# Fold behind the B gate, twelve stores in flight, a new launch order, and layer 1's bf16 copies split over its first two passes

## What was changed

Pass 0: `fold(0)` moves behind gate B, the second taps and the second gate B on all engines and in the load order, and `norm_sums` is issued inside the second taps. SyncE stores the fold's products, and a pass's second group of saved weights, after the y shuffle. Twelve stores may be in flight instead of four. The launch: x's first half goes out first, all from SyncE's queue, then the vectors, the second half, and the lags; the constants and the memory wait for weight 3; weight 0 waits for the first quarter of x's first half. Bands are built in other places. Layer 1: its mixer and output weights (chunks under `C_UP`) are stored in bf16 in its first pass (n = 1) and read in bf16 from n = 3 on; its up and down weights are still read in f32 in n = 1 and n = 3, and stored in n = 3.

```diff
--- before.py
+++ after.py
@@ -34,6 +34,9 @@
 NT = (NG + GC - 1) // GC
 BD = (2, 4, 6)
 BP = (7, 9)
+NST = 12
+BANDS_AT = ({(0, 3): (0,), (1, 0): (1, 2), (1, 1): (3,), (1, 2): (4,), (1, 3): (5, 6)},
+            {(0, 2): (0,), (0, 3): (1,), (1, 0): (2,), (1, 1): (3,), (1, 2): (4,), (1, 3): (5, 6)})
 RING = 10
 SLOT = 2048
 NLAG = NM * PH
@@ -129,7 +132,7 @@
 def weight(n, nlayers, c):
 
     l, ti = n % nlayers, n // nlayers
-    return ("f" if ti <= min(l, 1) else "w"), l * NW_L + c
+    return ("f" if ti <= (l > 0 and c >= C_UP) else "w"), l * NW_L + c
 
 
 def load_order(ntiles, nlayers):
@@ -147,11 +150,11 @@
         b = l * NWB_L
         seq += [weight(n, nlayers, c) for c in (C_G, C_V, C_G + 1, C_V + 1, C_C, C_H)]
         seq += [("c", l * NT + i) if n < nlayers else ("b", b + W_CONV + i) for i in range(NT)]
+        seq += [weight(n, nlayers, c) for c in (C_B, C_C + 1, C_H + 1, C_B + 1)]
         if n == 0:
             for hd in range(4):
                 seq += kv(0, hd) + (prod(0, hd - 1) if hd else [])
             seq += prod(0, 3)
-        seq += [weight(n, nlayers, c) for c in (C_B, C_C + 1, C_H + 1, C_B + 1)]
         seq += [weight(n, nlayers, C_OUT + i) for i in range(4)]
         seq += [("b", b + W_AQ + i) for i in range(4)]
         seq += [("b", b + W_VW + i) for i in range(4)]
@@ -291,7 +294,7 @@
         mld = [signal(f"mld{i}", 16) for i in range(2)]
         od = [signal(f"od{i}", 16) for i in range(8)]
         xs = [signal(f"xs{i}", 16) for i in range(2)]
-        st = [signal(f"st{i}", 16) for i in range(4)]
+        st = [signal(f"st{i}", 16) for i in range(NST)]
         gout = [signal(f"gout{j}", 16) for j in range(4)]
         gin = [signal(f"gin{j}", 16) for j in range(4)]
         yout = [signal(f"yout{j}", 16) for j in range(4)]
@@ -338,10 +341,10 @@
         cast_early = list(range(C_UP))
         saved_at = {c: place_of[("f", c)][0] for c in range(C_UP, C_K)}
         if ntiles > 1:
-            saved_at.update({l * NW_L + c: place_of[("f", l * NW_L + c)][1] for l in range(1, nlayers) for c in range(C_K)})
+            saved_at.update({l * NW_L + c: place_of[("f", l * NW_L + c)][c >= C_UP] for l in range(1, nlayers) for c in range(C_K)})
 
         def stored(kind, cid):
-            return st[store_at[(kind, cid)] % 4]
+            return st[store_at[(kind, cid)] % NST]
 
         def slot_free(q, p):
 
@@ -451,6 +454,8 @@
                     for jj in range(2):
                         in_group("C", n, sc, jj, s, 2 * jp + jj)
                         in_group("H", n, sh, jj, s, 2 * jp + jj)
+                        if n == 0 and (jp, s, jj) == (1, 0, 0):
+                            norm_sums(n)
                 free((sc, sh), ("H", n, 1, 2 * jp + 1))
 
             def conv(n):
@@ -498,7 +503,7 @@
                 for s in range(NS):
                     for jj in range(2):
                         in_group("B", n, p, jj, s, 2 * jp + jj)
-                if jp == 0:
+                if jp == 0 and n:
                     norm_sums(n)
                 free((p,), ("B", n, 1, 2 * jp + 1))
 
@@ -694,11 +699,11 @@
                 if n == 0:
                     mem_norm()
                 conv(n)
-                if n == 0:
-                    fold(0)
                 gate_b(n, 0)
                 taps(n, 1)
                 gate_b(n, 1)
+                if n == 0:
+                    fold(0)
                 attend(n)
                 up(n)
                 down(n)
@@ -950,15 +955,13 @@
                             chan(("R", n + 1, "mix", 0), RA[0], None)
 
             q.wait_ge(ini, "dummy")
-            for i in (1, 3):
-                e.dma_start(out=h[0].r3(2 * i, 2 * i + 2), in_=xT3[:, 2 * i:2 * i + 2, 0:T]).then_inc(xa[i].hit(0), 16)
             touch(AF.Square)
-            q.wait_ge(vld, 0)
             for c in range(8):
                 q.wait_ge(xa[c // 2], 0)
                 square(-1, "N", 0, c, h[0].c(c), RA[0])
             for n in range(NP):
                 if n == 0:
+                    q.wait_ge(vld, 0)
                     chan(("R", 0, "mix", 0), RA[0], None)
                     for c in range(8):
                         q.wait_ge(xa[4 + c // 2], 0)
@@ -984,9 +987,9 @@
                     q.wait_ge(rr, "ln", "M")
                     e.activation(out=rmem.full, in_=rmem.full, func=AF.Exp, scale=-0.5).then_inc(rr.hit("M"), 1)
                 conv(n)
+                swish_and_taps(n)
                 if n == 0:
                     fold(0)
-                swish_and_taps(n)
                 touch(AF.Ln)
                 attend(n)
                 up(n)
@@ -1048,10 +1051,9 @@
                 for s in range(NS):
                     for j in range(4):
                         gate_out(n, s, j)
-                        if n < nlayers and s:
-                            build_band(q, n, j + 2)
-                        elif 0 < n < nlayers and j >= 2:
-                            build_band(q, n, j - 2)
+                        if n < nlayers:
+                            for cc in BANDS_AT[n > 0].get((s, j), ()):
+                                build_band(q, n, cc)
                         if (s, j) == (0, 1):
                             for c in range(8):
                                 if n == 0:
@@ -1060,7 +1062,6 @@
                                     mix_in(n, 1, c, h[1].c(c))
                                 else:
                                     final(n - 1, 1, c)
-
             def taps2(n, s, j, between=lambda: None):
                 l = n % nlayers
                 cv, c = cva[s * 4 + j], chb[chb_of[(n, s, j)]]
@@ -1097,11 +1098,11 @@
                 taps2(n, 0, 1)
                 taps1(n, 1, 1)
                 taps2(n, 1, 0)
+                if n < nlayers:
+                    build_band(q, n, 8)
                 taps2(n, 1, 1)
                 if n < nlayers:
-                    for cc in range(6, NT):
-                        if cc not in BP:
-                            build_band(q, n, cc)
+                    build_band(q, n, 10)
 
             def conv_out(n, cc):
                 key = ("cw", n, cc)
@@ -1329,8 +1330,6 @@
             for l in range(DEPTH):
                 e.memset(gluh[l].full, 0.0).then_inc(ini.hit("gluh", l), 1)
                 e.memset(chh[l].full, 0.0).then_inc(ini.hit("chh", l), 1)
-            for cc in range(2):
-                build_band(q, 0, cc)
             for c in range(8):
                 add_square(-1, "N", 0, c)
             for c in range(8):
@@ -1355,9 +1354,9 @@
                     e.tensor_copy(out=glc.r3(0, NG, 0, HM), in_=gluh[n % nlayers].r3(0, NG)).then_inc(gh.hit(n, 0), 1)
                     taps(n)
                 conv(n)
+                gate_b(n)
                 if n == 0:
                     fold(0)
-                gate_b(n)
                 attend(n)
                 up(n)
                 down(n)
@@ -1386,8 +1385,8 @@
                 elif p >= 4:
                     for i in range(4):
                         q.wait_ge(xa[4 + i], 0)
-                elif p:
-                    for i in range(2 if p == 1 else 4):
+                else:
+                    for i in range((1, 2, 4, 4)[p]):
                         q.wait_ge(xa[i], 0)
                 slot = slots[p % RING]
                 if kind == "w":
@@ -1425,8 +1424,8 @@
                 store_at[(kind, cid)] = len(store_order)
                 store_order.append((kind, cid))
             i = store_at[(kind, cid)]
-            if i >= 4:
-                q.wait_ge(st[i % 4], *store_order[i - 4])
+            if i >= NST:
+                q.wait_ge(st[i % NST], *store_order[i - NST])
             slot = slots[(saved_at[cid] if kind == "f" else place_of[(kind, cid)][0]) % RING].full
             if kind == "c":
                 m = (min(NG, GC * (cid % NT + 1)) - GC * (cid % NT)) * NM * 128
@@ -1441,7 +1440,7 @@
                 l, hd = cid[0], cid[2]
                 out = wvw[l].rearrange("p (i r) -> p i r", r=2048)[:, :, hd * 512:(hd + 1) * 512]
                 src = slot[:, 0:2048].rearrange("p (i r) -> p i r", r=512)
-            q.e.dma_start(out=out, in_=src).then_inc(st[i % 4].hit(kind, cid), 16)
+            q.e.dma_start(out=out, in_=src).then_inc(st[i % NST].hit(kind, cid), 16)
 
         def pool_program(q):
             e = q.e
@@ -1614,15 +1613,15 @@
                 q.wait_ge(fed, "Vd", l, hd, 1)
                 store(q, "s", (l, "W", hd))
 
-            e.dma_start(out=vec.full, in_=vecs).then_inc(vld.hit(0), 16)
-            e.dma_start(out=lagf.full, in_=lags[0]).then_inc(lagd.hit(0), 16)
             for s in range(NS):
                 for i in range(4):
-                    if s == 0 and i % 2:
-                        continue
                     if s:
                         q.wait_ge(xa[i], 0)
                     e.dma_start(out=h[s].r3(2 * i, 2 * i + 2), in_=xT3[:, 2 * i:2 * i + 2, s * T:(s + 1) * T]).then_inc(xa[s * 4 + i].hit(0), 16)
+                if s == 0:
```

(11 more changed lines are left out.)

## What the kernel has to compute

```python
D_MODEL, BATCH, SEQ, DEPTH = 1024, 8, 4096, 2       # N_MEM 256, 4 heads of 256, D_FF 4096, K_A 3, K_B 31

def mixer_block(u, w_in, conv_a_w, conv_b_w, conv_b_bias, ln_b_g, ln_b_b, w_out):
    z = jnp.einsum("bsd,de->bse", u, w_in)
    b_a, c_a, h_a, v_b, g_b = jnp.split(z, [D_A, 2 * D_A, 3 * D_A, 3 * D_A + D_B], axis=-1)
    y_a = b_a * causal_dwconv(c_a * h_a, conv_a_w)
    glu = v_b * jax.nn.sigmoid(g_b)
    cb = causal_dwconv(glu, conv_b_w) + conv_b_bias.astype(glu.dtype)
    y_b = jax.nn.silu(layer_norm(cb, ln_b_g, ln_b_b))
    y = jnp.concatenate([y_a, y_b], axis=-1)
    return jnp.einsum("bse,ed->bsd", y, w_out)
...
    for l in range(DEPTH):
        u = rms_norm(h, norm_mix_g[l])
        h = h + mixer_block(u, w_in[l], ...)
        q_in = rms_norm(h, norm_x_g[l])
        m = rms_norm(mem, norm_mem_g[l])
        h = h + memory_cross_attention(q_in, m, w_q[l], w_kv[l], w_xo[l])
        h = h + sqrelu_mlp(rms_norm(h, norm_ffn_g[l]), w_up[l], w_down[l])
    return rms_norm(h, final_g)
```

## The kernel as it stood

| what | value |
|---|---|
| median of the runs | 3296.15 us (fastest 3295.7) |
| profiled execution: time, span of the slowest core | 3300.56 us, 3299.0 us |
| spans of the eight cores | 3275.2 to 3299.0 us |
| TensorE busy | 3170.5 us (96%) |
| VectorE, ScalarE, GpSimd busy | 53%, 42%, 10% |
| DMA | 440.06 MB, mean 133 GB/s |
| granted TensorE clock, mean of the cores | 0.990 to 0.993 |

### One profiled run, no edit

One profiled execution on the slowest core, in us unless ns is written; L12 is line 12 of the kernel. 1 busy time (PEld: TensorE's weight loads), 2 busy tenths in 40 slices (PEclk: granted clock), 3 DMA queues, 4 the chain that ended last, 5 costly groups with the idle time before them and its releaser, 6 DMA issues.

```text
span 3299.0 us, 50341 instructions; the slowest of 8 cores (3275.2 to 3299.0 us)
## 1 busy us (share of the span) xinstructions
PE 3170.5 (96%) x15954; PEld 1511.6 (46%) x16240; DVE 1765.0 (53%) x2906; ACT 1372.0 (42%) x2772; POOL 313.5 (10%) x448
## 2 busy tenths in 40 slices
PE   6599999899999999999999999999999999999998
PEld 2344544444454444444445444454445444454443
DVE  5566436764358533665446743476444853367433
ACT  3265312664137521465315731266413752157421
POOL 1122111121001000121000200011000100002000
PEclk9899999999999999999999999999999999999999
DMA  7965994657855222766867222253335522152221
GB/s 175 169 146 121 213 213 105 157 114 151 167 166 185 89 77 64 189 170 137 188 185 246 101 90 77 77 166 109 115 122 163 183 90 77 64 161 96 78 77 64
DMA packets 234368, 440.06 MB, mean 133 GB/s; under 512 B 112800, under 2 KB 126368, under 8 KB 233888
## 3 DMA queue, kind: packets, MB, share of 16 engines
q1 hardware_dynamic: 208640, 339.29, 31.7%
q0 software_dynamic: 24928, 96.48, 17.7%
q10 hardware_dynamic: 544, 1.05, 0.1%
HBM read 439.90 MB, written 100.66 MB: 164 GB/s over the span
## 4 chain that ended last, share of the span: by engine, by line
PE 88%; DMA 6%; issue 2%; ACT 2%; DVE 2%; SPq 0%; DVEq 0%; POOL 0%; ACTq 0%; POOLq 0%
PE ps L409 49%; PE ps L676 27%; PE ps L583 6%; DMA ybc<-arena 2%; DMA arena<-wts 1%; PE ps L622 1%; PE ps L476 1%; DMA arena<-xT 1%; ACT arena L836 1%; PE ps L603 1%; DMA wvw<-arena 1%; DMA arena<-ybc 1%; PE ps L515 0%; DVE arena L1237 0%; ACT arena L736 0%
## 5 line engine op out<-in xcount | busy, mean ns | idle before, releaser
L409 PE MATMUL ps<-arena 128*128 128x512 bf16 x8087 | 1801.0, 380 | 17.8 <-DMA arena<-wts 5.4
L409 PEld LDWEIGHTS ps<-arena 128*128 128x128 bf16 x8256 | 805.3, 98 | 974.6 <-issue 20.4
L676 PE MATMUL ps<-arena 128*128 128x512 bf16 x4016 | 883.4, 379 | 4.2
L1285 DVE TENSOR_TENSOR arena<-arena 128x512 bf16<-128x512 f32 x512 | 354.3, 692 | 505.2 <-ACT arena L932 505.2
L676 PEld LDWEIGHTS ps<-arena 128*128 128x128 bf16 x4096 | 400.6, 98 | 482.5
L932 ACT ACTIVATE arena<-ps 128x512 f32<-128x512 f32 x512 | 305.5, 597 | 553.2 <-PE ps L409 545.0
L736 ACT ACTIVATE arena<-arena 128x512 bf16<-128x512 f32 x392 | 239.6, 619 | 684.0 <-DVE arena L1316 679.4
L1027 DVE TENSOR_TENSOR arena<-arena 128x512 f32<-128x512 f32 x392 | 268.5, 689 | 140.5 <-ACT arena L736 138.1
L1314 DVE TENSOR_TENSOR arena<-ps,arena 128x512 f32<-128x512 f32 x128 | 88.5, 691 | 419.7 <-PE ps L676 419.7
L882 ACT ACTIVATE arena<-arena 128x512 bf16<-128x512 f32 x256 | 184.4, 720 | 125.0 <-DVE arena L1237 122.3
L583 PE MATMUL ps<-arena 128*128 128x512 bf16 x992 | 234.5, 379 | 1.7
(11 more groups left out here) (85 smaller groups left out, 1664.5 us busy)
## 6 DMA issues: line engine op xcount, KB each, us to landing
arena<-wtb SPq DMA_DIRECT2D x230, 512.0 KB, 4.7
arena<-wts POOLq DMA_DIRECT2D x170, 512.0 KB, 10.3
arena<-xT SPq DMA_DIRECT2D x78, 512.0 KB, 8.1
wtb<-arena SPq DMA_DIRECT2D x78, 512.0 KB, 10.2
arena<-wbf SPq DMA_DIRECT2D x60, 480.0 KB, 4.9
arena<-waq SPq DMA_DIRECT2D x32, 512.0 KB, 9.1
arena<-wvw SPq DMA_DIRECT2D x32, 512.0 KB, 7.4
outT<-arena SPq DMA_DIRECT2D x32, 512.0 KB, 5.1
```

Of the source, the lines that this page charges most:

```text
L409: ins = e.matmul(ps, lhsT=w3[:, k, jj * 128:(jj + 1) * 128], rhs=rhs(k), start=(k == 0), stop=(k == 7))
L676: ins = e.matmul(ps, lhsT=wk(p, 128)[:, k % 16, :], rhs=part(hid, k, s), start=(k == 0), stop=(k == 31))
L1285: e.tensor_tensor(out=part(hid, cc * 4 + j, s), in0=t.full, in1=t.full, op=ALU.mult).then_inc(hidd.hit(*key), 1)
```

## A guess before measuring

The prediction took the kernel as bound by TensorE, 96% busy, except in the first 210 us, where the change mainly acts. Its terms, 3 + 12 + 2 = 17 us off 3296, gave 3279 us, range 3258 to 3295.

## Measured

Run time stayed within half a per cent, down by 0.45%.

The changed kernel took 3281.73 us (median; 3280.11 to 3283.87) against 3296.15 us: a ratio of 0.9955, 95% interval 0.9943 to 0.9967, 14.4 us less. The profiled execution took 3280.11 us; its cores span 3265.4 to 3278.6 us, where before they spanned 3275.2 to 3299.0. TensorE is busy for 3163.8 us (before 3170.5). All ratios here compare executions in which no half of the chip ran at a lower clock than the other.

A forecast was written before the change was run, and what follows sets the result against it.

The forecast's parts named there:

- 2 to layer 1: Layer 1: mixer stores move from its second pass, with 12.6 us of TensorE idle in 440, to its first; 2 us gained.
- The fold's new place: Pass 0: gate B ahead of the layer-0 fold removes y and weight waits; 12 of 31 us kept.
- the 5.2 us wait for the shuffled y: Pass 0's output projection: the y shuffle runs under the fold, which removes this wait of about 5 us.
- 26 us of waits for weights: Layer-0 fold: 28 us of gate B cover loading the first six fold weights, which could remove most of these waits.
- The new wait: At the fold's end in pass 0: the four output weights come into freed slots right there, a wait of about 10 us.
- The launch order: Start of pass 0: x ahead of the vectors, lags and weight 0 brings the first half forward; about 3 us gained.
- The way to the other side: Output weights and product stores cost the whole gain; six stores ahead of layer 1's first-pass shuffle delay convolution 6 us: 3302 us.

## Review

### Why the prediction was right

The forecast was 3279 us in a range of 3258 to 3295, and 3281.7 us came, 14.4 us less than before. The total was right; the terms it was added up from were not, and that their errors cancelled is luck. It gave 15 of its 17 us to the launch (pass 0: 3 for the order of the first transfers, 12 for the fold's place) and 2 to layer 1. Pass 0 gained 8.2, the front of layer 1's second pass 11.2, and 5 were given back.

**Main cause: two parts of the change together took 11.2 us out of the front of pass 3, for which the prediction had 2 us; pass 0 gave the other 8.2.** The two parts are the layer-1 rule (mixer and output weights stored in bf16 in pass 1 and read in bf16 from pass 3 on) and the freer stores (issued behind the y shuffle, twelve in flight). The front, that is the time from the end of the down projection of pass 2 to the end of the first seven output groups of pass 3, fell from 102.7 to 91.5 us in the median of the cores, which is what passes without f32 weights need there (91.8 us in pass 2 of the kernel before). The waits that went were for the y shuffle and for f32 weights. TensorE's waits on core 6 of the kernel before, 1329 to 1433 us (total, times, longest):

```profile
PE ps L622 <- DMA arena<-ybc: 6.8, 3, 3.5
PE ps L409 <- DMA arena<-wts: 3.8, 2, 2.7
```

And SyncE's queue in that front, on core 4 before the change (start, time on the queue): the four weight stores (`wtb`) hold the queue for 15.95 us ahead of the y shuffle, whose first return (`arena<-ybc`) is issued at 1406.

```profile
1374.86 15.95 SPq L1444 DMA_DIRECT2D wtb<-arena  x4
1390.90 4.01 SPq L1596 DMA_DIRECT2D ybc<-arena  x2
1406.10 1.00 SPq L1602 DMA_DIRECT2D arena<-ybc  x2
```

After the change, on core 4: eight bf16 loads, no store, and a shuffle whose returns follow at once.

```profile
1362.09 6.16 SPq L1398 DMA_DIRECT2D arena<-wtb  x8
1368.83 1.10 SPq L1417 DMA_DIRECT2D arena<-waq  x2
1383.87 4.69 SPq L1595 DMA_DIRECT2D ybc<-arena  x2
1388.65 2.14 SPq L1601 DMA_DIRECT2D arena<-ybc  x2
```

The step that failed: the prediction saw 12.6 us of idle TensorE in the window around pass 3 and gave 2 us, without following the waits in it. Put on the old kernel alone, the layer-1 rule did gain the 11.2 us in pass 3, and cost 8.0 us in pass 1 (101.3 to 109.3 us), for a ratio of 0.9990 (0.9979 to 1.0002). Taken out of the changed kernel, it left pass 3 at 96.7 us: the later stores and the twelve in flight take 6 of the 11 us by themselves, and the bf16 reads the other 5. A kernel that read f32 there but stored nothing stood at 96.1 us, so those 5 are the reads. In short, either part alone gains in pass 3; the rule needs the freer stores so as not to lose it again in pass 1. Which does more of the freer stores' share, their place behind the shuffle or the twelve in flight, was not taken apart.

**The fold's new place, taken as 12 us, gained 8.4 us.** With the fold put back alone the first seven output groups of pass 0 ended at 211.6 us instead of 203.2 on the same chip. One step of the mechanism was right: the 5.2 us wait for the shuffled y went. The other failed: 28 us of gate B in front of the fold were to cover most of 26 us of waits for weights, and these waits grew, from 19.4 to 29.6 us between 85 and 205 us (median of the cores; on the slowest from 28.0 to 29.3). The fold itself, from its first product to its last, took 56.7 us instead of 64.3. The rest of the gain is that the same matmuls ran faster: from the end of the convolution to that of the output groups TensorE was busy for 75.2 us, and for 80.4 with the fold put back alone (79.4 before the change). At the fold's start 32 products took 5.32 us before, behind a wait and at a granted clock of 0.68; after, 64 took 7.15 us right behind gate B, at 1.00.

```profile
100.20 5.32 PE L515 MATMUL ps<-arena 128*128 128x256 bf16 x32 [2.74 <-DVE arena L1110]
124.86 7.15 PE L520 MATMUL ps<-arena 128*128 128x256 bf16 x64
```

(core 6 before, core 4 after.)

**The new wait was foreseen, in the wrong place.** About 10 us were expected for the output weights; they cost 5.8 us on the slowest core. The larger one stands inside the fold, 11.6 to 18.9 us on the eight cores, for the weight whose slot the first product's store frees. In the changed kernel that store is issued only when the y shuffle's last part has been stored, and that part's 256 KB store took 24.1 us amid six f32 loads. The two parts' stores before it took 5.2 and 4.1 us. Issuing two heads' product stores ahead of that return gained 2.4 us: where the store did go out 20 us earlier, it took 18.7 us to land. The Trainium skill ("DMA: Bandwidth & Descriptors", section "Queues, rings and completion order") states that each DMA engine takes packets in turn from the queues that have work; the trace agrees: from 134 to 150 us GpSimd's loads moved 654 packets and SyncE's queue 693, but 2.38 MB against 0.18 MB, since SyncE's were small. The 24.1 us are the price of that here. The wait for the weight costs again after its end: the 16 matmuls behind it took 3.57 us, where 16 like them took 1.91 us behind a wait of 1.1 us; the granted clock of the window from 160 to 180 us is 0.62, a mean of the levels 1.2 and 2.4 GHz.

**The launch order, taken as 3 us, gained nothing.** TensorE's second sum of squares came 3.0 us earlier (43.3 to 40.3 us), as forecast, and the lead lasted through gate B. Behind the fold it was gone: with the old order put back alone the output groups of pass 0 ended at 198.1 us against 199.4, and the kernel took 3276.8 to 3279.8 us against 3280.3 to 3283.5. (Most of the lead at the convolution's end is not the order's: 94.5 us before, 90.2 after, 91.3 with the old order. Whether the bands' new places or the twelve stores make the rest was not tried.) The step that failed: a lead ahead of a stage that runs at the pace of its transfers was added to the sum as if TensorE's work set that stage's end.

**About 5 us were given back after pass 0,** 1.4 and 1.5 us in the fronts of passes 6 and 7, the rest in smaller pieces. The prediction had no such term. It is there again when the changed kernel is measured on another chip (92.2 and 91.9 us against 91.0 and 90.9). On the later core of each pair more of it lies in the front of pass 2, 93.2 to 96.0 us where the other core needs 90.9 and the kernel before needed 91.5 to 91.9; 1.5 to 2.6 us of it are waits for the shuffled y. No run here shows the cause.

**The way to the other side** (six stores ahead of the first shuffle of pass 1 delay its convolution by 6 us, 3302 us) did not come: pass 1's front stayed at 100.9 us (101.3 before). Its convolution began 41.6 us into the pass on every core, before the change, after it, and with the layer-1 rule alone. With the rule alone, where the stores did cost 8.0 us, it was the four stores ahead of the second shuffle, not the six ahead of the first, that stood in SyncE's queue for 12.0 us.

### What to carry to other kernels

Moving a store to another pass moves its cost with it unless it also leaves the path: here the rule alone gained 11.2 us in one pass and lost 8.0 in another, and became a gain by issuing the stores behind the shuffle that a matmul waits for and by letting more of them fly. Work moved in front of a stage that is paced by transfers need not shorten its waits (here they grew by 10 us), and an earlier start does not add to the sum there; compare the stages' ends, core by core, instead of the launch's. In a ring of slots, look for the load that waits for a store: that store waits its turn, packet by packet, among the loads queued beside it, behind whatever small packets its own queue has in front of it.

### What the runs showed of the hardware

On core 4 of the changed kernel a 256 KB store to HBM took 24.1 us when issued amid six f32 loads of GpSimd's queue, where the two like it just before took 5.2 and 4.1 us; a 512 KB product store issued 20 us earlier than there, among the same loads, took 18.7 us. In 16 us of that stretch (134 to 150 us) the two queues moved nearly as many packets (654 and 693) but 2.38 and 0.18 MB. The DMA share was 0.98 to 1.01 from 138 to 150 us; once the loads were through it fell to 0.21 and 0.06 (152 to 154, 154 to 156 us), since the next load was waiting for a product store that SyncE issued only behind that one. In the runs of the changed kernel one core of each pair (0 and 1, 2 and 3, ...) spans about 10 us more than the other (3267.5 and 3276.6, 3265.4 and 3274.2 us), and which of the two it is changes from run to run. Before the change the two differed by 14 to 15 us, and 6 to 11 us of that were there at the end of pass 0's output groups; after it only 2 to 4 us were there. That the two cores of a pair hold each other up is not shown.
